# Moving steps of x and splitting the value eviction over two engines in a bidirectional mLSTM and pooling block

## The diff under test

Three things. The tiles of x take other places in the merged lists (in block 0 they start later; in blocks 1 to 4 and in the scan they end earlier), and the loads of two of the four pieces of the mixer's weights are split off into a step of their own one tile earlier. The value tile is evicted by ScalarE as a plain copy (into `VAF`, or from tile 16 into `VAR`); GpSimd multiplies it by the gate weights, from `VAR` into `VAF` and then `VAR` in place, and those who read it wait for GpSimd alone. The forward outputs `hf`, four ScalarE passes of 256 columns a chunk, become two VectorE passes of 512.

```diff
@@ -106,15 +106,15 @@
     def cb(h):
         return [("cb", d, T, h)] if upd else []
 
-    def ev(h):
-        return [("hf", T, h)] if d == 0 else [("ho", T, h)]
+    def ev(j):
+        return [("hf", T, j)] if d == 0 else [("ho", T, 2 * j), ("ho", T, 2 * j + 1)]
 
     out.append((0.8, [("B", d, T, 0)]))
     out.append((1.4, [("dn", d, T, 0)] + u(0)))
-    out.append((1.4, ev(0) + ev(1) + cb(0) + u(1)))
+    out.append((1.4, ev(0) + cb(0) + u(1)))
     out.append((0.8, cb(1) + [("B", d, T, 1)]))
     out.append((1.4, [("dn", d, T, 1)] + u(2)))
-    out.append((1.4, ev(2) + ev(3) + cb(2) + u(3)))
+    out.append((1.4, ev(1) + cb(2) + u(3)))
     out.append((0.1, cb(3) + ([("hfst", T)] if d == 0 and T < 30 else [])))
     return out
 
@@ -205,7 +205,7 @@
         if i < 3:
             fill += spread(i - 0.2, 1.0, a_list(b + 1))
         if i < 2:
-            tiles += spread(i - 0.2, 1.0, x_list([x for x in range(4 * b + 9, 4 * b + 13) if x < 32]))
+            tiles += spread(i - 0.2, 0.85, x_list([x for x in range(4 * b + 9, 4 * b + 13) if x < 32]))
     fill += spread(2.8, 1.1, [(0.0, [("ldu", 14)])] + bulk_list(15)[:4] + bulk_list(14)[:8] + bulk_list(15)[4:])
     out, placed, now, pd, bb, state = [], set(("xtr", x) for x in range(25)) | set(("vt", x, 1) for x in range(16)), 0.0, 0.0, 0.0, {}
     placed |= set(("conv", 4, cc) for cc in range(8)) | set(("q", 4, cc) for cc in range(8))
@@ -279,10 +279,11 @@
 def order():
     steps = [("xdma", x) for x in range(5)] + [("gdiag",), ("xstat", 0), ("grow", 0), ("grow", 1), ("xstat", 1)]
     for x in range(5):
-        steps += [s for _, e in x_list([x]) for s in e] + {2: [("wld", "mx")]}.get(x, [])
+        steps += [s for _, e in x_list([x]) for s in e] + {1: [("wld", "mx", 1)], 2: [("wld", "mx", 2), ("wld", "mx", 3)]}.get(x, [])
     for b in range(5):
-        steps += merged(a_list(b), b_list(b - 1) if b > 0 else [], x_list([x for x in range(4 * b + 5, 4 * b + 9) if x < 32]),
-                        fold_lists(b))
+        tiles = x_list([x for x in range(4 * b + 5, 4 * b + 9) if x < 32])
+        tiles = [(2.5, [])] + tiles + [(0.5, [])] if b == 0 else tiles + [(1.5, [])]
+        steps += merged(a_list(b), b_list(b - 1) if b > 0 else [], tiles, fold_lists(b))
     bulk = []
     for p in range(13, 6, -1):
         bulk += bulk_list(p)
@@ -318,7 +319,7 @@
 def mm_drain(st):
     kind = st[0]
     return {"grow": ("act", "grow"), "cT": ("act", "cTa") if kind == "cT" and st[1] % 2 else ("dve", "cTd"), "xT": ("dve", "uTd") if kind == "xT" and st[1] % 2 else ("act", "uTa"), "mx": ("act", "mx"),
-            "conv": ("act", "conv"), "q": ("dve", "q"), "gate": ("dve", "gb1"), "gc": ("act", "gx"), "vt": ("dve", "vt"), "S": ("dve", "SR"), "px": ("act", "px"),
+            "conv": ("act", "conv"), "q": ("dve", "q"), "gate": ("dve", "gb1"), "gc": ("act", "gx"), "vt": ("act", "vt"), "S": ("dve", "SR"), "px": ("act", "px"),
             "pz": ("act", "pz"), "mz": ("act", "mz"), "band": ("dve", "band"), "hT": ("dve", "ymt"), "wo": ("dve", "oo"),
             "aq": ("dve", "aqev"), "pfold": ("act", "pfold")}.get(kind)
 
@@ -347,7 +348,7 @@
             elif kind == "U":
                 self.take("pd", st, "dve", ("X",) + st[1:])
             elif kind == "B" and st[1] == 0:
-                self.take("bb", st, "act", ("hf", st[2], 2 * st[3] + 1))
+                self.take("bb", st, "dve", ("hf",) + st[2:])
             elif kind == "B":
                 self.take("bb", st, "dve", ("ho", st[2], 2 * st[3] + 1))
 
@@ -617,13 +618,12 @@
             e.dma_start(out=k.SR_s[T - 16, :, :].rearrange("p (h t) -> p h t", t=128), in_=k.SR[:, :, :]).then_inc(s["srst"], 16)
         elif kind == "vrst":
             T = a[0]
-            sp.after("dve", "vt", T, 1)
-            sp.after("pool", "va1", T)
+            sp.wait_ge("pool_vr", T - 15)
             e.dma_start(out=k.VAR_s[T - 16, :, :].rearrange("p (h e) -> p h e", e=257),
                         in_=k.VAR[T % 2][:, :, :]).then_inc(s[f"vrst{T % 2}"], 16)
         elif kind == "hfst":
             T = a[0]
-            sp.after("act", "hf", T, 3)
+            sp.after("dve", "hf", T, 1)
             e.dma_start(out=k.HF_s[T - 16, :, :], in_=k.HF[T % 2][:]).then_inc(s[f"hfst{T % 2}"], 16)
         elif kind == "ldpw":
             sp.after("pe", "aq", 1)
...
@@ -834,24 +833,26 @@
         elif kind == "va1":
             T = a[0]
             i = T % 4
+            pool.after("act", "gx", T // 4)
+            pool.after("act", "vt", T, 1)
+            vaf_free(pool, T)
             if T < 16:
-                pool.after("act", "gx", T // 4)
-                if T >= 4:
-                    pool.after("pe", "UU", T // 4 - 1, 3)
-                e.tensor_copy(out=k.VAF[i][:, :, 256:257], in_=k.W1[:, i, :].unsqueeze(2)).then_inc(s["pool_va1"], 1)
-            else:
-                pool.after("act", "gx", T // 4)
-                vaf_free(pool, T)
-                var_free(pool, T)
-                e.tensor_copy(out=k.VAF[i][:, :, 256:257], in_=k.GA[:, T - 16, 0:4].unsqueeze(2))
-                e.tensor_copy(out=k.VAR[T % 2][:, :, 256:257], in_=k.GA[:, T - 16, 4:8].unsqueeze(2)).then_inc(s["pool_va1"], 1)
+                e.tensor_copy(out=k.VAF[i][:, :, 256:257], in_=k.W1[:, i, :].unsqueeze(2))
+                e.tensor_tensor(out=k.VAF[i][:, :, 0:256], in0=k.VAF[i][:, :, 0:256], in1=k.W1[:, i, :].unsqueeze(2).broadcast_to([128, 4, 256]),
+                                op=ALU.mult).then_inc(s["pool_va"], 1)
+            else:
+                ga = k.GA[:, T - 16, :].unsqueeze(2)
+                e.tensor_copy(out=k.VAF[i][:, :, 256:257], in_=ga[:, 0:4, :])
+                e.tensor_tensor(out=k.VAF[i][:, :, 0:256], in0=k.VAR[T % 2][:, :, 0:256], in1=ga[:, 0:4, :].broadcast_to([128, 4, 256]),
+                                op=ALU.mult).then_inc(s["pool_va"], 1)
+                e.tensor_copy(out=k.VAR[T % 2][:, :, 256:257], in_=ga[:, 4:8, :])
+                pool.wait_ge("pool_va", T + 1)
+                e.tensor_tensor(out=k.VAR[T % 2][:, :, 0:256], in0=k.VAR[T % 2][:, :, 0:256], in1=ga[:, 4:8, :].broadcast_to([128, 4, 256]),
+                                op=ALU.mult).then_inc(s["pool_vr"], 1)
         elif kind == "wld":
             if a[0] == "mx":
-                pool.wait_ge("xt3", 16)
-                load_w_mx(pool, k, w_in_v, 1)
-                pool.wait_ge("xt4", 16)
-                load_w_mx(pool, k, w_in_v, 2)
-                load_w_mx(pool, k, w_in_v, 3)
+                pool.wait_ge("xt3" if a[1] == 1 else "xt4", 16)
+                load_w_mx(pool, k, w_in_v, a[1])
             elif a[0] == "wo2":
                 pool.wait_ge("utst1", 80)
                 pool.after("pe", "pz", 15, 3)
@@ -1014,8 +1015,7 @@
             act.after("dve", "gz", b)
             if b < 4:
                 if b >= 1:
-                    act.after("dve", "vt", 4 * b - 1, 1)
-                    act.after("pool", "va1", 4 * b - 1)
+                    act.wait_ge("pool_va", 4 * b)
                     act.after("dve", "X1", b - 1, 3)
                 e.activation(out=k.W1[:, :, :], in_=k.ZW[:, :, 0:4], func=AF.Exp)
                 e.activation(out=k.DB[:], in_=GP[:, 16:20], func=AF.Exp, scale=-1.0).then_inc(s["act_gx"], 1)
@@ -1044,15 +1044,16 @@
                 act.after("pe", "B", 0, 31, 1)
             e.activation(out=k.CB[T % 2][h][:, :, :], in_=k.CS[h][:, :, :], func=AF.Copy,
                          scale=k.GD[:, T - 16, 4 * d + h:4 * d + h + 1]).then_inc(s["act_cb"], 1)
-        elif kind == "hf":
-            T, h = a
-            act.after("dve", "dn", 0, T, h // 2)
-            if T >= 18:
-                act.wait_ge(f"hfst{T % 2}", 16 * nth_of(T - 2, 2))
-            else:
-                act.after("pe", "pfold", 15)
-            e.activation(out=k.HF[T % 2][:, h * 256:(h + 1) * 256], in_=k.BB[:, h % 2, 0:256], func=AF.Copy,
-                         scale=k.DN[:, 4 + h:5 + h]).then_inc(s["act_hf"], 1)
+        elif kind == "vt":
+            T, half = a
+            act.after("pe", "vt", T, half)
+            if T < 16:
+                vaf_free(act, T)
+            else:
+                var_free(act, T)
+            dst = k.VAF[T % 4] if T < 16 else k.VAR[T % 2]
+            e.activation(out=dst[:, 2 * half:2 * half + 2, 0:256], in_=mm(act, k, kind, *a)[:].rearrange("p (h e) -> p h e", e=256),
+                         func=AF.Copy).then_inc(s["act_vt"], 1)
         elif kind == "px":
             T, half = a
             act.after("pe", "px", T, half)
@@ -1203,20 +1204,15 @@
                     op = e.tensor_tensor(out=k.ZW[:, :, 4 * d:4 * d + 4], in0=k.ZG[:, :, 4 * d:4 * d + 4],
                                          in1=GP[:, 16 * d:16 * d + 16].rearrange("p (t h) -> p t h", h=4), op=ALU.add)
                 op.then_inc(s["dve_gz"], 1)
-        elif kind == "vt":
-            T, half = a
-            h0 = 2 * half
-            src = mm(dve, k, kind, *a)[:].rearrange("p (h e) -> p h e", e=256)
```

(30 more changed lines are left out.)

## What the kernel has to compute

```python
u = rms_norm(x, norm_in_g)
pool_x, pool_z, m_x, m_z = split(u @ w_in, 4)
y_pool = pool_mixer(pool_x, pool_w, pool_scale) * silu(pool_z)
# mLSTM branch
c = silu(centred_depthwise_conv(m_x, conv_w, conv_b))
q, k, v = headwise(c, w_q), headwise(c, w_k), headwise(m_x, w_v)
gates = concat([q, k, v]) @ w_gates + b_gates        # for both directions
h = mlstm(q, k, v, gates[fwd]) + flip(mlstm(flip(q), flip(k), flip(v), flip(gates[bwd])))
y_m = (group_norm(h) * mh_norm_w + skip_w * c) * silu(m_z)
out = rms_norm(x + concat([y_pool, y_m]) @ w_out, norm_out_g)
```

```python
num = (q k^T * tril) (w v) + q C ;  den = the same with ones in place of v
h   = num / max(|den|, floor)
C   = decay * C + k^T (w v)         # the 257th column of (w v) is w itself
```

## Baseline

| | before |
|---|---|
| median of 3 runs | 842.16 us (839.93 to 843.6) |
| profiled execution, its time | 840.51 us |
| its span, slowest core | 839.5 us (cores 833.2 to 839.5) |
| PE busy | 698.9 us, 83% |
| VectorE busy | 435.9 us, 52% |
| ScalarE busy | 378.4 us, 45% |
| GpSimd busy | 210.8 us, 25% |
| chain that ended last | PE 63%, DVE 12%, issue 10%, DMA 6%, ACT 5%, POOL 2% |

### One profiled run, no edit

One profiled execution on the slowest core, in us unless ns is written; L12 is line 12 of the kernel. 1 busy time (PEld: TensorE's weight loads), 2 busy tenths in 40 slices (PEclk: granted clock), 3 DMA queues, 4 the chain that ended last, 5 costly groups with the idle time before them and its releaser, 6 DMA issues.

```text
span 839.5 us, 16297 instructions; the slowest of 8 cores (833.2 to 839.5 us)
## 1 busy us (share of the span) xinstructions
PE 698.9 (83%) x5260; PEld 434.0 (52%) x5260; DVE 435.9 (52%) x905; ACT 378.4 (45%) x680; POOL 210.8 (25%) x305
## 2 busy tenths in 40 slices
PE   3589868999998678788878569999999999999666
PEld 1246434656554344454457345666566666666532
DVE  2551423523457737855767444545565655555444
ACT  4343524566745645555645343444333344434421
POOL 2540203030301000011101023333333333333343
PEclk9998978999999988988999899999999999999979
DMA  8931656585994832585958683556555554545411
GB/s 181 165 90 32 125 147 114 104 154 113 163 226 107 203 123 78 139 199 108 198 151 169 115 193 83 158 132 127 163 136 146 123 141 121 126 128 128 115 36 75
DMA packets 91970, 111.93 MB, mean 133 GB/s; under 512 B 46624, under 2 KB 64928, under 8 KB 90864
## 3 DMA queue, kind: packets, MB, share of 16 engines
q1 hardware_dynamic: 81760, 98.04, 44.6%
q0 software_dynamic: 10128, 12.86, 12.6%
HBM read 78.73 MB, written 34.88 MB: 135 GB/s over the span
## 4 chain that ended last, share of the span: by engine, by line
PE 63%; DVE 12%; issue 10%; DMA 6%; ACT 5%; POOL 2%; SPq 1%; DVEq 1%; ACTq 0%; POOLq 0%
PE ps_mm L1610 13%; PE ps_mm L1398 12%; PE ps_mm L1567 8%; PE ps_mm L1414 6%; PE ps_mm L1555 6%; PE ps_pd L1519 3%; PE ps_bb L1506 3%; DVE sb_cs L1271 2%; DMA sb_xt<-xl 2%; ACT sb_hn L1097 2%; DVE sb_xn L1134 2%; DMA sb_ut<-sb_xn 2%; DMA sb_c<-C_s 2%; PE ps_bb L1503 2%; DVE sb_vaf L1214 1%
## 5 line engine op out<-in xcount | busy, mean ns | idle before, releaser
L1398 PE MATMUL ps_mm<-sb_ut,sb_w_mx 128*128 128x512 bf16 (+1 forms) x512 | 136.1, 419 | 16.9 <-DMA sb_ut<-sb_xn 12.2
L1271 DVE SCALAR_TENSOR_TENSOR sb_cs<-sb_cs,sb_gd,ps_pd 128x514 f32<-128x514 f32 x112 | 83.9, 749 | 44.5 <-PE ps_pd L1519 39.9
L1398 PEld LDWEIGHTS ps_mm<-sb_ut,sb_w_mx 128*128 128x128 bf16 x512 | 52.6, 106 | 81.7 <-issue 38.7
L990 ACT ACTIVATE sb_mxt<-ps_mm 128x512 bf16<-128x512 f32 (+1 forms) x64 | 37.8, 595 | 117.4 <-PE ps_mm L1398 117.3
L1045 ACT ACTIVATE sb_cb<-sb_cs,sb_gd 128x514 bf16<-128x514 f32 x120 | 84.9, 722 | 7.5 <-DVE sb_cs L1271 7.0
L1414 PE MATMUL ps_mm<-sb_mxt,sb_cd 128*128 128x512 bf16 x320 | 80.7, 385 | 7.7 <-DVE sb_sr L1242 5.4
L1134 DVE SCALAR_TENSOR_TENSOR sb_xn<-sb_xt,sb_ssr,sb_g_in 128x1024 bf16<-128x1024 f32 x32 | 44.8, 1400 | 44.4 <-POOL sb_ssr L799 44.4
L902 POOL TENSOR_TENSOR sb_tt<-sb_tt,sb_c 128x1024 f32<-128x1024 f32 x15 | 31.9, 2127 | 137.9 <-DVE sb_tt L1311 137.9
L1063 ACT ACTIVATE sb_px<-ps_mm 128x512 bf16<-128x512 f32 x34 | 20.3, 597 | 98.9 <-PE ps_mm L1555 98.9
L1001 ACT ACTIVATE sb_ctb<-ps_mm,sb_sm 128x512 bf16<-128x512 f32 x64 | 43.8, 686 | 45.1 <-PE ps_mm L1414 45.0
L1610 PE MATMUL ps_mm<-sb_w_out,sb_ypt 128*128 128x512 bf16 x256 | 62.7, 389 | 0.0
(11 more groups left out here) (165 smaller groups left out, 1261.6 us busy)
## 6 DMA issues: line engine op xcount, KB each, us to landing
sb_xt<-xl SPq DMA_DIRECT2D x32, 512.0 KB, 5.1
sb_oo<-xl SPq DMA_DIRECT2D x16, 512.0 KB, 7.0
out<-sb_oo SPq DMA_DIRECT2D x16, 512.0 KB, 2.9
HF_s<-sb_hf SPq DMA_DIRECT2D x14, 512.0 KB, 4.5
sb_hf<-HF_s SPq DMA_DIRECT2D x14, 512.0 KB, 7.4
VAR_s<-sb_var SPq DMA_DIRECT2D x16, 257.0 KB, 4.0
UT_s<-sb_ut SPq DMA_DIRECT2D x8, 512.0 KB, 4.9
C_s<-sb_ctb SPq DMA_DIRECT2D x4, 1024.0 KB, 9.7
```

The source lines that it names most:

```text
L990: e.activation(out=k.MXT[b % 2][:, cc, 4:4 + n], in_=mm(act, k, kind, *a)[:, 0:n], func=AF.Copy).then_inc(s["act_mx"], 1)
L1271: op = e.scalar_tensor_tensor(out=k.CS[h][:, :, :], in0=k.CS[h][:, :, :], scalar=scale, in1=k.PD[:, :, 0:257], op0=ALU.mult, op1=ALU.add)
L1398: op = e.matmul(ps[:, 0:n], lhsT=k.WMX[:, kc, cc * 128:(cc + 1) * 128], rhs=k.UT[b % 2][:, kc, 2:2 + n], start=(kc == 0), stop=(kc == 7))
```

## Measured

Run time went down by 1.5%.

The changed kernel is faster: the ratio to the kernel before is 0.9854, 95% interval 0.9809 to 0.990, some 12 us. It took 828.28 and 830.94 us, against 842 us before; two more of its runs, 854.60 and 906.56 us, in which the cores of one die had a lower clock than the other's, raise its median to 842.77 us and are left out of the ratio. The profiled execution took 828.28 us with a span of 827.2 us on its slowest core.

What follows compares the result with a forecast made beforehand. TensorE, executing in order, was taken to set the pace up to about 420 us, its idle time being the gain: 842 - 9 - 2 - 5 + 4, about 830 us, 828 with some clock gained back; 812 to 840 us, 8 times in 10.

Steps and rivals of the forecast that it cites:

- Earlier x steps: Up to about 420 us: placing x steps 4 to 8 us earlier cuts TensorE's waits, 9 us plus 2 us in block 0.
- The first part: Next block's projection: two waits for a transposed x tile, 12.2 us in all, mostly go; 9 us gained.
- The second part: First block: tiles come later, but projections before them are no longer held up by in-order waiting; 2 us gained.
- Values and outputs in the scan: Forward scan: VectorE loses about 1.35 us in each of 16 steps, PSUM banks come free sooner; 5 us gained.
- GpSimd's latency ahead of the block update: Block matrix updates: weighted values come some 2 us later, which may cost 1 us in each of four blocks, 4 us.
- The way to the other side: DMA queue: reverse-value store waits for GpSimd, holds transposes; GpSimd also delays x statistics; about 855 us; slower by over 0.5%: 0.11.

## Review

### Why the prediction was right, and where its terms were wrong

The forecast was 828 us (range 812 to 840), 14 us below the kernel before; measured were 828.28 and 830.94 us, a ratio of 0.9854, some 12 us. The total came out, but in part by luck: two of its terms were off by a factor of three or four in opposite directions.

**The main cause of the measured outcome.** Three things gain 28 us (earlier x steps, outputs on VectorE, values of the scan off VectorE) and one gives some 16 of it back. With the value tiles of blocks 0 to 3 left on VectorE and everything else changed, the kernel took 811.7 us against 840.0. Moving those tiles too, which is the change as it was made, costs 15.6 us on the slowest core: TensorE's block state update then stands right behind GpSimd's pass of 1.9 us over the last value tile, waits 8.3 us in four blocks, and runs on at a lower clock after each wait (granted 0.95 against 0.98 from 75 to 250 us). In the mean of the eight cores these blocks take 13.4 us longer, 8.2 us idle and 5.2 us busy.

**Earlier x steps: 9 us for two waits for a transposed tile and 2 us in block 0, was forecast.** With the x steps alone the kernel took 831.2 us against 839.9, ratio 0.9902. The first part has the mechanism that was named: the two waits, 12.2 us before, are gone, and with them a granted clock of 0.84, now 1.00, around the first. The second part failed: in the whole change the waits for normalised x in the first blocks stayed (15.6 us before, 16.1 after), and block 1 starts no earlier (74.4 us before, 74.0 with the x steps alone, in the mean of the cores). And a cost was not foreseen: half of the cores run at a lower clock at the end of block 0 and are some 8 to 10 us later than the others from there on, so that the slowest core gains 8.7 us where the mean gains 13.1.

**Values and outputs in the scan: 5 us, was forecast; measured some 20 on the slowest core** (from 831.2 us with the x steps alone to 811.7 us with the outputs and the values of the scan moved as well), 14 in the mean of the cores in one execution. The step that failed was to count the outputs as a burden that VectorE takes over, so that only 1.35 us net a chunk would be saved, and to read the gain from one line of waits, 7.3 us of state updates waiting for VectorE. With the outputs moved alone the kernel got faster, 834.2 us against 839.9. The bank of an output is then free 3.1 us after its matmul instead of 4.0, and a wait for a transposed tile falls from 5.1 to 1.2 us in the mean of the cores. And with x steps and outputs changed, moving the values of the scan alone brought 13.4 us more (825.1 to 811.7 us): TensorE's wait for a value's bank, 5.1 us in core 2, went away, and the granted clock from block 5 to the first pooling projection rose from 0.96 to 0.98. That a value's bank would come free sooner was in the forecast; its size was not.

**GpSimd's latency ahead of the block update: 1 us in each of four blocks, was forecast; measured 13 to 16 us.** Place and mechanism were right. The pass itself was priced right, 1.9 us, but it hides behind nothing: the four waits are 2.1 us on average, not 1, and the fall of the clock behind a wait was not counted.

**The way to the other side,** that the store of reverse values would wait for GpSimd and hold up the transposes behind it, to 855 us: the DMA queue does wait for it, 48.8 us in 60 to 420 us (30.5 us for VectorE before), but in the whole change the transposes come early enough: TensorE waits for one on two of the eight cores only, 2.9 and 3.9 us. With the x steps as before it came true in part: moving the values as well as the outputs raised that wait from 1.2 to 5.7 us in the mean of the cores, the queue's wait for this store's data went from 33.0 to 63.7 us in core 2, and the kernel with both moves took 840.9 us, no gain.

What is not settled is how the outputs' 6.5 us divide between the shorter way to a free bank, ScalarE being free for the state copies, and stores that hold up the transposes less.

### What to carry to other kernels

A pass may go to a slower engine where its result is used a step later, and not where the critical engine stands right behind it: the same move gained 13.4 us in the scan and lost 15.6 us in the blocks ahead of it. So price a move stage by stage, and test it stage by stage, since the sum hides both. Two moves that take the same wait do not add up, and a move can put back a wait that another has taken: in the scan the values gained 11.1 us with the x steps early and 2.2 us without. Of a single-buffered PSUM bank, ask how long it is from the matmul to its last read: here one pass on the engine that makes the scale freed it 0.8 us sooner than two on a less busy one.

### What the runs showed of the hardware

A short wait of TensorE can cost more than its length: behind one of 2.48 us, five matmuls took 2.34 us instead of 1.24 us at a granted clock of 0.50, and four such waits of 8.3 us in all made four blocks 13.4 us longer.

In the changed kernel six of the eight cores had a granted clock of 0.55 to 0.68 from 64 to 84 us, with TensorE busy almost throughout, and two had 1.00; before, all eight lay between 0.84 and 0.93. One core of each kind (PE, PEld, DVE, ACT and POOL busy, granted clock, DMA share, GB/s):

```profile
64.00:84.00 20.00, 19.78 (x147) 14.10 (x149) 1.06 (x3) 4.76 (x9) 0.95 (x3) 0.60 0.00 1
64.00:84.00 20.00, 17.84 (x173) 11.54 (x170) 3.77 (x5) 10.83 (x20) 4.62 (x12) 1.00 0.33 61
```

This goes with the earlier x steps: in the four kernels that have them 19 of 32 cores had 0.54 to 0.70 there and 13 had 0.97 to 1.00; in the four without them all 32 lay between 0.84 and 0.97. A core with the low clock starts block 1 at 75 to 82 us, one with the high clock at 69 to 72 us. The program is the same on all cores, so they drift apart there; why it takes some of them was not tried.
